# Hybrid encoder layer on one core: the second pair's weight sums by transfers, seams and last stage in another order, and a token tile's four sums on GpSimd

## The chip, the cores and the metric

One core of a Trainium2 chip runs the whole kernel. The metric is the device time of one execution in microseconds (us); lower is better. For the kernel before, three such times stand below, and beside them the time and the trace of one profiled execution.

## The reference

Two request groups, 512 and 256 tokens of width 1024, go through one encoder layer in float32:

```
h = x + token_mixer(rmsnorm(x, norm_mix))        # retention + HGRN2 branches, gates, w_out
h = h + conv_ffn(rmsnorm(h, norm_ffn))
y = rmsnorm(h, norm_final)

def conv_ffn(hn, w_ffn_in, conv_w, conv_b, w_ffn_down):
    u, v = jnp.split(hn @ w_ffn_in, 2, axis=-1)          # 1024 -> 2 x 2816
    uc = conv_b + sum over 3 taps of shifted u * conv_w  # along the tokens
    return (jax.nn.gelu(uc) * v) @ w_ffn_down            # 2816 -> 1024
```

The change lies in the last two fifths of the kernel: from the second RMSNorm through `conv_ffn` to the final norm.

## The kernel before, in words

**Precision and products.** Each float32 operand of a matmul is kept as two fp32r parts: "hi" (ScalarE copies and rounds, lines 747 and 763) and "lo" (VectorE subtracts hi from the source, lines 1280 and 1301). A product is three passes: hi by hi, hi by lo, lo by hi.

**Seven products per pair.** The feed-forward part multiplies by 2x2 blocks in Strassen-Winograd form: seven products instead of eight, named A11, A12, S2, S1, S3, A22 and S4 by the sum of blocks that each takes. On the token side the forms are sums of four blocks of a token tile: tiles 0 to 2 give the upper row of blocks, tiles 3 to 5 the lower. The four sums (S1 to S4) of tile pair c are made by `combine_tokens` (lines 412 to 421): for c = 0 by GpSimd (POOL), for c = 1 (the fifth token tile, tile 4) and c = 2 (tile 5) by VectorE. On the weight side a "pair" j is 2 x 128 x 1024 floats; pairs 0 to 21 are the columns of `w_ffn_in`, pairs 22 to 32 (here q0 to q10) the rows of `w_ffn_down`. A weight block or sum of one pair is a "piece" of 128x512. One product of pairs 0 to 21 is 12 matmuls of 128x384 (line 1815); one product of a down pair is 9 matmuls of 128x512 (line 1899).

**Weights.** SyncE (SP, lines 476, 479 and 482) loads pair j into one of two raw buffers (q10 has a third of its own) in three transfers: the first half of 512 KB (blocks B11 and B21), then B12 and B22 of 256 KB each. Each waits until the previous pair of that buffer has been split far enough; SP takes its list in order. GpSimd adds blocks to blocks by accumulating transfers from DRAM (`sum_weights`, line 364): S3 and S1 in place in the raw buffer, A22 on top of S2 in `tb`. S2 itself is an addition of two 128x512 tiles: for pair 1 by GpSimd (line 1541), for all later pairs by VectorE (`sum_three`, line 1276). Pair 0 has all its sums by GpSimd additions.

**Ring and order.** Pieces go through a ring of eight places. `ORD` is the order of all products on TensorE, `PLACE` the place of each piece; a place is free again when the product eight places back is done. `STAGES` has five stages: some pairs of `w_ffn_in` and then two (in the last stage three) down pairs; each stage ends with the products A22 and S4 of its last pair, and then come all products of its down pairs. ScalarE and VectorE keep an order written out by hand: `hi_upto(p)` and `lo_upto(p)` split all pieces up to place p, and stand between the copies of PSUM (`first_copy`, `second_copy`, `third_copy` on ScalarE, `join_first`, `join_last`, `join_third` on VectorE), the convolution (`centre`, `conv`), `gelu`, `gate`, `gate_sums` and the splitting of the gated values. So ScalarE splits up to six places ahead of a product's own place and VectorE five ahead. Product A22 of a pair waits for `third_copy`, its S4 for `join_third`; product S1 of the next pair waits for `join_last` of the pair before.

**Where the lines are.** The first two pairs are woven by hand with the forms of tiles 4 and 5 (list after `hi_upto(BASE + 3)` on ScalarE, and after `lo_upto(BASE + 3)` on VectorE). In the last stage the order on VectorE after the last S4 is: join, convolution of pair 21, pieces, gate, gate sums, gate splits, and then `down_sums` of A11, which adds three PSUM tiles to h. Product S2 of the down pairs waits for these, since it uses the same banks.

```
    return out + [(hi - 1, A22), (hi - 1, S4)]          # end of taken(): the seam of a stage
            for d, (lo, hi, qs) in enumerate(STAGES):
                ffn(lo, hi, d)
                down(hi, qs, d)
```

Of the kernel before, what the change touches and what calls it, by code (L numbers as in the profile page):

```python
# [101 lines left out]
for _d, (_lo, _hi, _qs) in enumerate(STAGES):  # L102
    for _f in taken(_lo, _hi) + [(down_pair(_q), _x) for _x in DOWN[_d] for _q in _qs]:
        ORD[_f], PLACE[_f], PIECES[_p], FREED[_p] = len(ORD), _p, _f, (True, len(ORD) + 1)
        _p += 1
# [116 lines left out]
def build(nc, x_s, x_p, units, pairs, vec, w_final, ident_d, masks_d, rot_d, strips_d, y_s, y_p):  # L222
    with ExitStack() as ctx:
# [84 lines left out]
        three_sum = sem("three_blocks_summed")  # L308
        pw_ld = [sem(f"pair_b12_loaded{b}") for b in range(3)]
# [10 lines left out]
        def source(i, x):  # L320

            r = raws[raw_of(i)]
            if i == 0 and x in FIRST:
                return FIRST[x]
            return {A11: r[:, 0, 0:PIECE], A12: r[:, 0, PIECE:UNIT], S4: r[:, 1, PIECE:UNIT], S3: r[:, 1, 0:PIECE],
                    S1: r[:, 0, 0:PIECE], S2: seconds[raw_of(i)], A22: seconds[raw_of(i)]}[x]

        FIRST = {S1: sums0[:, A22, 0, :, 2 * P:3 * P], S2: sums0[:, S4, 1, :, 2 * P:3 * P], A22: sums0[:, S4, 0, :, 2 * P:3 * P]}
# [16 lines left out]
        def sum_weights(pool, j, x):  # L345
# [7 lines left out]
            elif x == S1:  # L353
                pool.wait_ge(pu_ld[b], 16 * loads_of(j))
                pool.wait_ge(flo, ORD[j, A11] + 1)
                if j == 1:
                    pool.wait_ge(first_sum, 5)
                else:
# [69 lines left out]
        def _(sp):  # L428
# [35 lines left out]
            for j in SEQ:  # L464
# [14 lines left out]
                sp.dma_start(raws[b][:, 1, 0:PIECE], pairs[j, 1][:, 0:PIECE]).then_inc(pw_ld[b], 16)  # L479
                if prior is not None:  # L480
# [15 lines left out]
        def _(act):  # L496
# [235 lines left out]
            def hi_piece(i, x):  # L732
# [6 lines left out]
                elif x == S2 and i == 1:  # L739
                    act.wait_ge(first_sum, 5)  # L740
# [100 lines left out]
            hi_form(5, S1)  # L841
            hi_form(4, S2)
            hi_upto(BASE + 5)
            hi_form(5, S2)
            hi_form(4, S3)
            hi_form(5, S3)
            hi_upto(BASE + 6)
# [4 lines left out]
            second_copy(0)  # L852
# [7 lines left out]
            for d, (lo, hi, qs) in enumerate(STAGES):  # L860
                for i in range(lo, hi):
# [15 lines left out]
                    hi_upto(PLACE[i, S3] + 6)  # L877
                    if i > 0:
                        third_copy(i)
                    if i > lo and i < NF - 1:  # L880
# [45 lines left out]
        def _(dve):  # L926
# [440 lines left out]
            def gate_sums(i):  # L1367

                q = i // 2
                dve.tensor_tensor(GATE[S3], ge[:, 0:HALF], ge[:, HALF:T], ALU.subtract).then_inc(gs_done, 1)  # L1370
# [28 lines left out]
            combine_tokens(dve, 1, S1, s_done, 4)  # L1399
# [5 lines left out]
            combine_tokens(dve, 1, S2, s_done, 4)  # L1405
# [4 lines left out]
            combine_tokens(dve, 1, S3, s_done, 4)  # L1410
            combine_tokens(dve, 2, S3, s_last, 0)
            lo_upto(BASE + 6)
            lo_form(4, S3)
            lo_form(5, S3)
            combine_tokens(dve, 1, S4, s_done, 4)
# [11 lines left out]
            for d, (lo, hi, qs) in enumerate(STAGES):  # L1427
# [25 lines left out]
                if hi == NF:  # L1453
# [4 lines left out]
                    gate_lo(NF - 1, GATES[1:3])  # L1458
                    gate_sums(NF - 1)
                    gate_lo(NF - 1, GATES[3:])  # L1460
                for n, x in enumerate(DOWN[d]):
# [11 lines left out]
                    if n < 6:  # L1473
# [42 lines left out]
        def _(pool):  # L1516
# [19 lines left out]

            sum_weights(pool, 1, S3)
# [442 lines left out]
```

## Time and profile before

| what | us |
|---|---|
| median of 3 executions | 1253.89 |
| lowest and highest of them | 1251.87, 1253.98 |
| the profiled execution, its own time | 1251.73 |
| its span in the trace | 1249.9 |
| TensorE busy with matmuls | 1210.8 (97%) |
| VectorE, ScalarE, GpSimd busy | 810.6, 528.0, 97.7 |

The span runs from the first to the last recorded instruction; 1.8 us of the execution's own time lie around it. Places in the trace are microseconds from the start of the span. The feed-forward part begins at about 737 us.

### The profile page before, as it was taken

The page shows a single profiled execution, that of the slowest core. Times are in us where ns is not written, and L with a number is a line of the kernel's source. Part 1 is how long each engine was busy: PE and PEld are TensorE (multiplying, and loading weights), DVE is VectorE, ACT ScalarE, POOL GpSimd, SP SyncE. Part 2 cuts the span into 40 slices and gives each one's busy share as a digit, 9 for nine tenths or more (in the row PEclk, how much of TensorE's full clock was granted, in tenths as well). Part 3 has the DMA queues.
Part 4 walks back from the last instruction along what each step waited for, and adds up shares of the span by engine and source line. Part 5 has one row for each costly group of instructions (what it writes and reads, how often), then busy time and mean ns, then how long its engine had stood idle before and what let it go on. Part 6 is the DMA issues. An engine that isn't in the chain of part 4 may idle for free.

```text
span 1249.9 us, 18439 instructions
## 1 busy us (share of the span) xinstructions
PE 1210.8 (97%) x6989; PEld 1102.4 (88%) x6989; DVE 810.6 (65%) x1217; ACT 528.0 (42%) x832; POOL 97.7 (8%) x109
## 2 busy tenths in 40 slices
PE   5999999999999999999999996999999999999987
PEld 5999899999999998888888886989989989989975
DVE  7494586377368463223323497797896897897887
ACT  5353345245146242221222245553544635535654
POOL 0000000000000000000000131112112111121120
PEclk8999999999999999999999998999999999999999
DMA  4311111211111111212124124546556455465552
GB/s 173 137 35 51 64 51 37 77 34 50 34 63 50 34 51 60 76 51 67 56 78 178 42 65 96 123 102 163 118 120 135 113 124 127 110 152 123 142 99 101
DMA packets 41760, 111.31 MB, mean 89 GB/s; under 512 B 4576, under 2 KB 4832, under 8 KB 41696
## 3 DMA queue, kind: packets, MB, share of 16 engines
q1 hardware_dynamic: 27296, 83.90, 19.8%
q0 software_dynamic: 13824, 25.17, 12.7%
q10 hardware_dynamic: 576, 1.38, 0.3%
q8 instruction: 41, 0.67, 0.2%
q14 instruction: 23, 0.19, 0.1%
HBM read 107.28 MB, written 3.15 MB: 88 GB/s over the span
## 4 chain that ended last, share of the span: by engine, by line
PE 92%; DVE 4%; ACT 2%; DMA 1%; DVEq 1%; issue 1%; SPq 0%; ACTq 0%
PE ps L1572 44%; PE ps L1815 24%; PE ps L1899 11%; PE ps L1669 3%; PE ps L1609 3%; PE ps L1662 1%; PE ps L1679 1%; PE ps L1597 1%; DVE af L1301 1%; PE ps L1599 1%; PE ps L1554 1%; DMA tb<-in_pairs 0%; PE ps L1645 0%; DVE ring L1280 0%; PE ps L1650 0%
## 5 line engine op out<-in xcount | busy, mean ns | idle before, releaser
L1572 PE MATMUL ps<-hn,ring 128*128 128x256 f32 (+1 forms) x2544 | 461.8, 337 | 0.3 <-DVE hn L958 0.3
L1572 PEld LDWEIGHTS ps<-hn,ring 128*128 128x128 f32 x2544 | 387.6, 190 | 46.7 <-issue 0.7
L1815 PE MATMUL ps<-af,ring 128*128 128x384 f32 x1848 | 327.8, 337 | 14.5 <-DVE v L1332 4.7
L1815 PEld LDWEIGHTS ps<-af,ring 128*128 128x128 f32 x1848 | 322.1, 189 | 19.5 <-DVE af L1301 7.8
L1899 PE MATMUL ps<-ring,gf 128*128 128x512 f32 x693 | 160.3, 392 | 2.4 <-DVE h L1258 2.2
L929 DVE TENSOR_TENSOR ring<-raw,ring 128x1024 fp32r<-128x1024 f32 x68 | 83.2, 1224 | 119.2 <-ACT ring L504 114.8
L1899 PEld LDWEIGHTS ps<-ring,gf 128*128 128x128 f32 x693 | 131.0, 189 | 30.4 <-issue 3.2
L747 ACT ACTIVATE ring<-raw 128x512 fp32r<-128x512 f32 x164 | 96.2, 622 | 56.9 <-DMA raw<-in_pairs 47.1
L1280 DVE TENSOR_TENSOR ring<-raw,ring 128x512 fp32r<-128x512 f32 x164 | 107.7, 685 | 13.9 <-ACT ring L747 13.7
L553 ACT ACTIVATE sig<-ps 128x768 f32<-128x768 f32 x36 | 29.2, 812 | 179.9 <-PE ps L1572 179.9
L504 ACT ACTIVATE ring<-raw 128x1024 fp32r<-128x1024 f32 x68 | 71.6, 1055 | 28.7 <-PE ps L1572 10.3
L364 POOL DMA_DIRECT2D raw<-in_pairs x64 | 56.4, 911 | 309.9 <-DVE ring L1280 162.8
L1007 DVE TENSOR_TENSOR pt<-ps,strips 128x512 f32<-128x512 f32 (+1 forms) x48 | 28.5, 601 | 65.4 <-PE ps L1599 65.4
L1572 PE MATMUL ps<-gated,ring 128*128 128x512 f32 (+1 forms) x384 | 68.2, 337 | 0.0
L1572 PE MATMUL ps<-ring,merged 128*128 128x512 f32 x288 | 66.8, 391 | 0.1
L1572 PEld LDWEIGHTS ps<-gated,ring 128*128 128x128 f32 x384 | 59.6, 190 | 7.9
L1258 DVE TENSOR_TENSOR h<-ps,h 128x512 f32<-128x512 f32 x87 | 55.8, 686 | 12.9 <-PE ps L1572 7.8
L1572 PEld LDWEIGHTS ps<-ring,merged 128*128 128x128 f32 x288 | 53.6, 188 | 11.4 <-issue 0.5
L566 ACT ACTIVATE yc<-tree_k 128x768 f32<-128x768 f32 x28 | 25.7, 916 | 76.6 <-DVE tree_k L1094 41.5
L747 ACT ACTIVATE ring<-tb 128x512 fp32r<-128x512 f32 x64 | 39.5, 623 | 42.3 <-DVE tb L1276 20.4
L1526 POOL TENSOR_TENSOR sums<-raw 128x512 f32<-128x512 f32 x1 | 1.3, 1289 | 706.5 <-DMA raw<-in_pairs 706.5
L1280 DVE TENSOR_TENSOR ring<-tb,ring 128x512 fp32r<-128x512 f32 x64 | 43.7, 685 | 17.2 <-ACT ring L747 17.1
(169 smaller groups left out, 1221.2 us busy)
## 6 DMA issues: line engine op xcount, KB each, us to landing
raw<-in_units SPq DMA_DIRECT2D x68, 512.0 KB, 3.4
raw<-in_pairs SPq DMA_DIRECT2D x33, 512.0 KB, 4.0
raw<-in_pairs SPq DMA_DIRECT2D x66, 256.0 KB, 3.9
raw<-in_pairs POOLq DMA_DIRECT2D x64, 256.0 KB, 4.1
tb<-in_pairs POOLq DMA_DIRECT2D x32, 256.0 KB, 4.4
strips<-in_strips SPq DMA_DIRECT2D x4, 896.0 KB, 4.6
x_in<-in_x_s SPq DMA_DIRECT2D x4, 512.0 KB, 5.4
h<-in_x_s SPq DMA_DIRECT2D x1, 2048.0 KB, 7.8
```

The lines of the kernel that those rows point to most:

```text
L364: pool.dma_start(out, block, accum_op=ALU.add).then_inc(t_sum[x][b], 16)
L504: act.activation(ring[:, 2 * slot:2 * slot + 2, 0, :], pieces(raw[:, slot % 2, :]), ACT.Copy).then_inc(hi_split, 1)
L553: ins = act.activation(sig[:, u % 2, :], dense(u), ACT.Sigmoid)
L747: act.activation(place_of(i, x, 0), source(i, x), ACT.Copy).then_inc(fhi, 1)
L929: dve.tensor_tensor(ring[:, 2 * slot:2 * slot + 2, 1, :], pieces(raw[:, slot % 2, :]), ring[:, 2 * slot:2 * slot + 2, 0, :].bitcast(F32), ...
L1258: return dve.tensor_tensor(hs, ps[:, bank, :], hs, ALU.add).then_inc(h_up, 1)
L1280: dve.tensor_tensor(place_of(i, x, 1), source(i, x), place_of(i, x, 0).bitcast(F32), ALU.subtract).then_inc(flo, 1)
L1572: ins = pe.matmul(out, w if stationary_w else x, x if stationary_w else w, start=start and i == 0, stop=stop and i == 2)
L1609: ins = pe.matmul(ps[:, 6 + m // 4, col:col + 64], pt[:, (i % 4) * NS + c * P:(i % 4) * NS + (c + 1) * P], rv[:, m * P + 64 * a:m * P + 64 ...
L1669: ins = pe.matmul(out(c * P, P), yc[:, c * P:(c + 1) * P], facing(tree_q[:], what, c * P, P), start=True, stop=True)
L1815: ins = pe.matmul(ps[:, bank, 0:HALF], ring[:, p, a, k * P:(k + 1) * P], af[:, x, b, k, :], start=first and k == 0 and j == 0, stop=k == H ...
L1899: ins = pe.matmul(ps[:, down_bank(hi, x, t), :], gate_place(q, x, b)[:, t * P:(t + 1) * P], ring[:, p, a, :], start=q == q0 and j == 0 and ...
```

## The change

- `ORD` and `PLACE`: the first product of a stage's down pairs (A11 of its first down pair) moves ahead of the last two products (A22, S4) of the stage's last pair, in all five stages; TensorE's program follows.
- Pair 1: its S2 and A22 are no longer made by a GpSimd addition and an accumulating transfer late in the order. SP loads B11 into `tb` and B21 into `fourth` (a part of `gs`), 256 KB each, between pair 1's B12 and B22; GpSimd issues an accumulating transfer of the S3 tile into `tb` (which gives S2) and, when that has landed, one of `tb` into `fourth` (which gives A22). The wait of S1's sum for the GpSimd addition goes.
- The four `combine_tokens` of c = 1 move from VectorE to GpSimd, ahead of its first `sum_weights`.
- ScalarE's and VectorE's lists for the first two pairs are reordered where they were interleaved with these.
- Last stage: on ScalarE `third_copy` of pair 21 goes ahead of one `hi_upto`; on VectorE `down_sums` of A11 go ahead of the last pair's `gate_sums`.

```diff
--- before.py
+++ after.py
@@ -100,7 +100,8 @@
     FREED[_p] = (False, _p // 2 + 1)
 _p = 2 * U_D
 for _d, (_lo, _hi, _qs) in enumerate(STAGES):
-    for _f in taken(_lo, _hi) + [(down_pair(_q), _x) for _x in DOWN[_d] for _q in _qs]:
+    _up, _down = taken(_lo, _hi), [(down_pair(_q), _x) for _x in DOWN[_d] for _q in _qs]
+    for _f in _up[:-2] + _down[:1] + _up[-2:] + _down[1:]:
         ORD[_f], PLACE[_f], PIECES[_p], FREED[_p] = len(ORD), _p, _f, (True, len(ORD) + 1)
         _p += 1
 PLACES = _p
@@ -306,6 +307,7 @@
         pv_ld = [sem(f"pair_v_loaded{b}") for b in range(3)]
         fhi, flo, fdone, first_sum = sem("piece_hi"), sem("piece_lo"), sem("product_done"), sem("first_weights_combined")
         three_sum = sem("three_blocks_summed")
+        b11_ld, b21_ld, second_sum = sem("second_pair_b11_loaded"), sem("second_pair_b21_loaded"), sem("second_pair_three_summed")
         pw_ld = [sem(f"pair_b12_loaded{b}") for b in range(3)]
         t_sum = {x: [sem(f"weights{x}_summed{b}") for b in range(3)] for x in (S1, S3, A22)}
         s_done, s_last, fyhi, fylo = sem("tokens_combined"), sem("last_tokens_combined"), sem("forms_hi"), sem("forms_lo")
@@ -322,9 +324,12 @@
             r = raws[raw_of(i)]
             if i == 0 and x in FIRST:
                 return FIRST[x]
+            if i == 1 and x == A22:
+                return fourth
             return {A11: r[:, 0, 0:PIECE], A12: r[:, 0, PIECE:UNIT], S4: r[:, 1, PIECE:UNIT], S3: r[:, 1, 0:PIECE],
                     S1: r[:, 0, 0:PIECE], S2: seconds[raw_of(i)], A22: seconds[raw_of(i)]}[x]
 
+        fourth = gs[:].rearrange("p a n -> p (a n)")[:, 0:PIECE]
         FIRST = {S1: sums0[:, A22, 0, :, 2 * P:3 * P], S2: sums0[:, S4, 1, :, 2 * P:3 * P], A22: sums0[:, S4, 0, :, 2 * P:3 * P]}
 
         def place_of(i, x, a):
@@ -353,9 +358,7 @@
             elif x == S1:
                 pool.wait_ge(pu_ld[b], 16 * loads_of(j))
                 pool.wait_ge(flo, ORD[j, A11] + 1)
-                if j == 1:
-                    pool.wait_ge(first_sum, 5)
-                else:
+                if j > 1:
                     pool.wait_ge(three_sum, SEQ.index(j) - 1)
                 out, block = r[:, 0, 0:PIECE], v[:, 0:PIECE]
             else:
@@ -477,6 +480,9 @@
                 if prior is not None:
                     sp.wait_ge(flo, ORD[prior, S3] + 1)
                 sp.dma_start(raws[b][:, 1, 0:PIECE], pairs[j, 1][:, 0:PIECE]).then_inc(pw_ld[b], 16)
+                if j == 1:
+                    sp.dma_start(seconds[b], pairs[j, 0][:, 0:PIECE]).then_inc(b11_ld, 16)
+                    sp.dma_start(fourth, pairs[j, 0][:, PIECE:UNIT]).then_inc(b21_ld, 16)
                 if prior is not None:
                     sp.wait_ge(flo, ORD[prior, S4] + 1)
                 sp.dma_start(raws[b][:, 1, PIECE:UNIT], pairs[j, 1][:, PIECE:UNIT]).then_inc(pv_ld[b], 16)
@@ -737,7 +743,7 @@
                 elif i == 0:
                     act.wait_ge(first_sum, FIRST_SUMS.index(x) + 1)
                 elif x == S2 and i == 1:
-                    act.wait_ge(first_sum, 5)
+                    act.wait_ge(second_sum, 16)
                 elif x == S2:
                     act.wait_ge(three_sum, SEQ.index(i) - 1)
                 else:
@@ -839,17 +845,17 @@
             hi_upto(BASE + 4)
             first_copy(0)
             hi_form(5, S1)
+            hi_upto(BASE + 5)
             hi_form(4, S2)
-            hi_upto(BASE + 5)
             hi_form(5, S2)
+            hi_upto(BASE + 6)
             hi_form(4, S3)
             hi_form(5, S3)
-            hi_upto(BASE + 6)
+            second_copy(0)
             hi_form(4, A22)
             act.wait_ge(flo, ORD[0, S1] + 1)
             hi_form(5, A22)
             hi_upto(BASE + 7)
-            second_copy(0)
             hi_form(4, S4)
             third_copy(0)
             act.wait_ge(flo, ORD[0, A22] + 1)
@@ -874,9 +880,11 @@
                     if i > lo:
                         gelu(i - 1)
                     hi_upto(PLACE[i, S1] + 6)
-                    hi_upto(PLACE[i, S3] + 6)
+                    if i < NF - 1:
+                        hi_upto(PLACE[i, S3] + 6)
                     if i > 0:
                         third_copy(i)
+                    hi_upto(PLACE[i, S3] + 6)
                     if i > lo and i < NF - 1:
                         gate_hi(i - 1)
                 hi_upto(PLACE[hi - 1, A22] + 6)
@@ -1367,6 +1375,8 @@
             def gate_sums(i):
 
                 q = i // 2
+                if i == 1:
+                    dve.wait_ge(flo, ORD[1, A22] + 1)
                 dve.tensor_tensor(GATE[S3], ge[:, 0:HALF], ge[:, HALF:T], ALU.subtract).then_inc(gs_done, 1)
                 dve.wait_ge(g32_done, i + 1)
                 dve.wait_ge(gs_done, 4 * q + 1)
@@ -1396,23 +1406,19 @@
                     residual(3 * row + t, half, down_bank(hi, x, t), x in (S2, S3))
 
             lo_upto(BASE + 3)
-            combine_tokens(dve, 1, S1, s_done, 4)
             weigh2(5)
             combine_tokens(dve, 2, S1, s_last, 0)
             lo_upto(BASE + 4)
             lo_form(4, S1)
             lo_form(5, S1)
-            combine_tokens(dve, 1, S2, s_done, 4)
             combine_tokens(dve, 2, S2, s_last, 0)
             lo_upto(BASE + 5)
             lo_form(4, S2)
             lo_form(5, S2)
-            combine_tokens(dve, 1, S3, s_done, 4)
+            lo_upto(BASE + 6)
             combine_tokens(dve, 2, S3, s_last, 0)
-            lo_upto(BASE + 6)
             lo_form(4, S3)
             lo_form(5, S3)
-            combine_tokens(dve, 1, S4, s_done, 4)
             combine_tokens(dve, 2, S4, s_last, 0)
             lo_upto(BASE + 7)
             lo_form(4, A22)
@@ -1456,6 +1462,7 @@
                     lo_upto(PLACE[down_pair(qs[-1]), A11] + 5)
                     gate(NF - 1)
                     gate_lo(NF - 1, GATES[1:3])
+                    down_sums(d, hi, qs, A11, range(3))
                     gate_sums(NF - 1)
                     gate_lo(NF - 1, GATES[3:])
                 for n, x in enumerate(DOWN[d]):
@@ -1470,7 +1477,7 @@
                         elif n == 2:
                             gate_lo(hi - 1)
                         continue
-                    if n < 6:
+                    if 0 < n < 6:
                         down_sums(d, hi, qs, x, range(3))
                     if n == 2:
                         dve.wait_ge(fin_ld, 16)
@@ -1534,14 +1541,21 @@
             for x in SUMS:
                 combine_tokens(pool, 0, x, s_done, 0)
 
+            pool.wait_ge(y_done, NT + 5)
+            pool.wait_ge(fylo, FORMS.index((1, S4)) + 1)
+            for x in SUMS:
+                combine_tokens(pool, 1, x, s_done, 4)
             sum_weights(pool, 1, S3)
+            sum_weights(pool, 1, S1)
             b = raw_of(1)
-            pool.wait_ge(pu_ld[b], 16)
+            pool.wait_ge(b11_ld, 16)
             pool.wait_ge(t_sum[S3][b], 16)
-            pool.tensor_tensor(seconds[b], raws[b][:, 0, 0:PIECE], raws[b][:, 1, 0:PIECE], ALU.add).then_inc(first_sum, 1)
-            sum_weights(pool, 1, S1)
+            pool.dma_start(seconds[b], raws[b][:, 1, 0:PIECE], accum_op=ALU.add).then_inc(second_sum, 16)
+            pool.wait_ge(b21_ld, 16)
+            pool.wait_ge(second_sum, 16)
+            pool.dma_start(fourth, seconds[b], accum_op=ALU.add).then_inc(t_sum[A22][b], 16)
             for j, x in SUMMED:
-                if (j, x) not in ((1, S3), (1, S1)):
+                if j > 1:
                     sum_weights(pool, j, x)
 
 
@@ -1871,16 +1885,15 @@
                         pe.wait_ge(fylo, FORMS.index((5, S3)) + 1)
                     pe.wait_ge(p12_cp, i + 1)
                     product(i, S3, bank, False)
-                pair_end(hi - 1)
-                pair_end2(hi - 1)
-
-            def down(hi, qs, d):
+            def down(hi, qs, d, products):
 
                 order, base, q0, q1 = DOWN[d], down_base(d), qs[0], qs[-1]
                 for n, x in enumerate(order):
                     last = d == len(STAGES) - 1 and n == 6
                     steps = [(q, t) for t in range(3) for q in qs] if last else [(q, t) for q in qs for t in range(3)]
                     for q, t in steps:
+                        if (n > 0 or q > q0) == (products == "first"):
+                            continue
                         if t == 0:
                             pe.wait_ge(flo, ORD[down_pair(q), x] + 1)
                             pe.wait_ge(g_lo, gate_form(q, x))
@@ -1906,7 +1919,10 @@
 
             for d, (lo, hi, qs) in enumerate(STAGES):
                 ffn(lo, hi, d)
-                down(hi, qs, d)
+                down(hi, qs, d, "first")
+                pair_end(hi - 1)
+                pair_end2(hi - 1)
+                down(hi, qs, d, "others")
 
 
 def _tables():
```

## Rows read from the trace of the kernel before

**Rows 1.** Part 1 of the page: busy us (share of the span) xinstructions

```profile
PE 1210.8 (97%) x6989; PEld 1102.4 (88%) x6989; DVE 810.6 (65%) x1217; ACT 528.0 (42%) x832; POOL 97.7 (8%) x109
```

**Rows 2.** Windows: us; busy PE, PEld, DVE, ACT, POOL; PEclk; DMA share; GB/s

```profile
737.00:772.00 35.00, 24.07 (x134) 22.05 (x132) 26.94 (x44) 16.74 (x33) 6.87 (x7) 0.96 0.47 121
```

**Rows 3.** PE's timeline: start us, us, line, xcount [idle before <-releaser]

```profile
762.58 4.43 PE L1815 MATMUL ps<-af,ring 128*128 128x384 f32 x24 [1.05 <-DVE af L1301]
771.67 18.65 PE L1815 MATMUL ps<-af,ring 128*128 128x384 f32 x94 [4.66 <-DVE v L1332]
...
789.81 32.26 PE L1815 MATMUL ps<-af,ring 128*128 128x384 f32 x184
```

**Rows 4.** Windows of PE alone: us, busy, PEclk, DMA share, GB/s

```profile
772.00:774.00 2.00, 2.00 (x7) 0.50 0.71 123
```

**Rows 5.** ACT's timeline around 770 us

```profile
769.80 0.63 ACT L747 ACTIVATE ring<-tb 128x512 fp32r<-128x512 f32 x1 [7.26 <-DMA tb<-in_pairs]
```

**Rows 6.** POOL's timeline from 722 us

```profile
722.00 1.73 POOL L418 TENSOR_TENSOR hy<-hy 128x512 f32<-128x512 f32 x1
...
741.07 1.01 POOL L364 DMA_DIRECT2D raw<-in_pairs  x1 [15.64 <-DMA raw<-in_pairs]
745.30 1.48 POOL L1541 TENSOR_TENSOR tb<-raw 128x512 f32<-128x512 f32 x1 [3.21 <-DMA raw<-in_pairs]
...
763.90 0.89 POOL L364 DMA_DIRECT2D tb<-in_pairs  x1 [5.18 <-DVE ring L1280]
```

**Rows 7.** PE's timeline at the first seam

```profile
822.66 4.43 PE L1815 MATMUL ps<-af,ring 128*128 128x384 f32 x24 [0.58 <-ACT v L799]
```

**Rows 8.** PE's timeline in the last stage

```profile
1189.62 4.46 PE L1815 MATMUL ps<-af,ring 128*128 128x384 f32 x24 [1.25 <-ACT v L799]
1193.91 12.44 PE L1899 MATMUL ps<-ring,gf 128*128 128x512 f32 x54
1208.51 26.41 PE L1899 MATMUL ps<-ring,gf 128*128 128x512 f32 x108 [2.15 <-DVE h L1258]
```

**Rows 9.** DVE's timeline from 711 us

```profile
711.38 1.23 DVE L1294 TENSOR_TENSOR hy<-ps,vecs 128x1024 f32<-128x1024 f32 x1 [0.23 <-PE ps L1554]
...
719.73 1.16 DVE L1314 TENSOR_SCALAR hxn<-h,stat 128x1024 f32<-128x1024 f32 x1
...
722.51 3.46 DVE L1301 TENSOR_TENSOR af<-sums,af 128x512 fp32r<-128x512 f32 x2
...
740.36 0.76 DVE L1314 TENSOR_SCALAR hxn<-h,stat 128x1024 f32<-128x1024 f32 x1
741.21 1.29 DVE L1280 TENSOR_TENSOR ring<-raw,ring 128x512 fp32r<-128x512 f32 x2
...
745.55 2.39 DVE L1301 TENSOR_TENSOR af<-hy,af 128x512 fp32r<-128x512 f32 x2
...
771.07 0.55 DVE L1332 TENSOR_TENSOR v<-ps,mid 128x384 f32<-128x384 f32 x1
```

**Rows 10.** DMA issues by line: xcount, KB each, median us to landing

```profile
raw<-in_pairs POOLq DMA_DIRECT2D x64, 256.0 KB, 4.1
...
h<-in_x_p SPq DMA_DIRECT2D x1, 1024.0 KB, 10.4
```

**Rows 11.** DVE's timeline in the last stage

```profile
1182.44 0.69 DVE L1280 TENSOR_TENSOR ring<-raw,ring 128x512 fp32r<-128x512 f32 x1
...
1185.79 1.29 DVE L1280 TENSOR_TENSOR ring<-raw,ring 128x512 fp32r<-128x512 f32 x2
...
1194.11 0.56 DVE L1332 TENSOR_TENSOR v<-ps,mid 128x384 f32<-128x384 f32 x1 [2.08 <-PE ps L1815]
```

**Rows 12.** SP's timeline in the last stage

```profile
1184.01 0.43 SPq L479 DMA_DIRECT2D raw<-in_pairs  x1
```

**Rows 13.** ACT's timeline in the last stage

```profile
1188.04 1.15 ACT L747 ACTIVATE ring<-raw 128x512 fp32r<-128x512 f32 x2 [1.28 <-DMA raw<-in_pairs]
```

**Rows 14.** POOL's timeline in the last stage

```profile
1189.03 1.76 POOL L364 DMA_DIRECT2D raw<-in_pairs  x2 [14.62 <-DMA raw<-in_pairs]
```

## Prediction

> **What bounds the kernel now.** I read part 1 of the page first: TensorE is busy 97% of the span [rows 1]. Only what shortens its work or its idle time moves the end, and the change removes no matmul. So I went through TensorE's idle time, by windows and then by its timeline. The densest is the 35 us in which the feed-forward part starts: busy 24.07 of 35.00, so 10.9 us idle [rows 2], in six waits, of which the last is the longest: 4.66 us in front of product S1 of pair 1, for VectorE's `join_last` [rows 3]. It costs more than its length: behind it the granted clock stood at 0.50, the lower of its two levels (1.2 GHz) [rows 4], and 94 matmuls took 18.65 us, against 184 in 32.26 us later [rows 3]: 0.198 and 0.175 us each, 2.2 us in all. The timelines of ScalarE and GpSimd name the cause: `join_last` stands in VectorE's list behind the piece A22 of pair 1; ScalarE sat 7.26 us until its transfer had landed, at 769.80 [rows 5], and GpSimd had issued that only at 763.90, once piece S2 was split [rows 6].
>
> The rest is small. At the end of each of the first four stages TensorE waits 0.58 us for `third_copy` (the first of four equal waits) [rows 7]. In the last stage it waits 1.25 us there and 2.15 us for `down_sums` of A11, and then runs 108 matmuls in 26.41 us where 54 took 12.44 before: 0.245 against 0.230, 1.5 us lost to the clock [rows 8].
>
> **The change, part by part. Start.** *The fifth tile's sums.* VectorE loses four sums. An addition of 128x512 with both inputs in SBUF takes 0.69 us and lets the next start after 0.60 (two take 1.29) [rows 9]: 2.4 us less. GpSimd's own addition at 745.30 goes too [rows 6]; beside it two subtractions of VectorE took 2.39 instead of 1.29 [rows 9]: 1.1 less. Against this stand four new GpSimd sums from about 739.6, just ahead of the scaling at 740.36, to 746. While GpSimd added at 722.00 it took 1.73 [rows 6], and VectorE's two subtractions took 3.46, 1.13 more each; the scaling took 1.16 against 0.76 alone; an operation that reads PSUM was not stretched (1.23) [rows 9]. Behind 739.6 VectorE has the scaling (740.36), two pieces (741.21) and then the PSUM read of tile 5: 0.4 + 1.1 + 1.1 = 2.6 us more. Net work: 3.5 - 2.6 = 0.9 less. Bounds: nothing collides, 3.5 less; a fourth operation is hit, 0.2 more.
>
> The port rule of the Trainium skill (SBUF — State Buffer, Who interferes with whom) says that a VectorE instruction with two SBUF inputs contends with a GpSimd instruction that reads SBUF, that whoever holds the pair holds it for the whole instruction, and that one with a single SBUF input stays clear. By that rule, the trace agrees: 1.73 where both inputs lie in SBUF, 1.23 for the PSUM read. By it more of the list could be hit than I count; that is rival C.
>
> *The lists.* In the window VectorE was idle 35.0 - 26.94 = 8.1 us [rows 2]; some 4 are the wait for the transfer, the other 4 mostly waits for ScalarE's copies. The new lists let ScalarE split a piece before the forms that wait for sums, and `second_copy` before a form. Following both lists, I find about 1.5 of the 4 gone (bounds 0 and 4). So product S4 of pair 0, now at 762.58 [rows 3], starts at 762.6 - 0.9 - 1.5 = 760.2.
>
> *Pair 1's sums.* GpSimd now issues the S3 transfer after its four sums, at 746.1 instead of 741.07 [rows 6]. That one landed at 745.3, where the addition that waited for it started: 4.2 us. So S3 is there at 750.3; then come two linked transfers from SBUF to SBUF, a kind the trace does not show. The nearest rows: GpSimd's 256 KB accumulating transfers from DRAM, 4.1 us median, and as the far bound the longest landing, 10.4 us [rows 10]. I take 4.3, as size and issuer are the same: S2 at 754.7, A22 at 759.0. ScalarE asks for S2 at 758.3 and for A22 at about 760.5; both are hidden, with 1.5 us to spare at the second. SP's two extra loads (736 to 738) are hidden too: nothing needs pair 1's B22 before 763. The transfer for pair 2's S3 now queues behind, at 755.5, landing at 760; VectorE asks at 762.4. Hidden.
>
> What is late next? From the start of S4, TensorE has two products, 4.4 us (24 matmuls in 4.43). VectorE has two joins, five pieces, one sum and `join_last` itself: 3 x 0.5 + 6 x 0.6 = 5.1. So the wait of 4.66 becomes 0.7, a gain of 3.9 to which the earlier start adds 2.4. With so short a wait the clock should stay up: 2.2 more (bound 0). Start: 2.4 + 3.9 + 2.2 = 8.5 us.
>
> **Seams.** The moved product needs nothing recent and takes 12.44 / 6 = 2.07 us [rows 8]; `third_copy` and `join_third` need 1.2 together. Four waits of 0.58 go: 2.3 us. In these stages the later place of S4 delays only work with slack.
>
> **Last stage.** Here I find a cost that the order brings. `lo_upto` walks by places, and piece S4 of pair 21 is one place later. Before, VectorE split it at 1182.44, ahead of the convolution of pair 20; now it comes with the pair at 1185.79 [rows 11], done at 1186.4 instead of 1183.05. SP's transfer of q9's B22 waits for this piece, and q10's three are queued behind it: the second of them, issued at 1184.01 [rows 12], moves to 1187.4. Two engines need q10's loads. ScalarE's split that waited for the first one until 1188.04 [rows 13] moves to 1191.4, and `third_copy` of pair 21 stands behind it: A22 can start at 1192.4. S3 ended at 1188.37 and the moved product covers 2.07, so a wait of 2.0 takes the place of 1.25. And GpSimd, which waited for q10's B12 until 1189.03 and then issued q10's and q9's S3 [rows 14], issues them 3.4 later, q9's landing at 1193.3 + 4.6 = 1197.9 (4.6 lies between the median of 4.1 and the 5.0 from 1184.01 to 1189.03). `sum_three` of q9 needs it, and now stands ahead of `join_last` of pair 21, which before ran at 1194.11 [rows 11]. From there the list is unchanged: sum, piece, join, gate split, convolution, sum and copy, GELU, gate, two splits, 8.7 us, so q10's A12 form is ready at 1206.6. TensorE asks for it at 1188.4 + 2.1 + 2.0 + 4.4 + 4 x 2.07 = 1205.1: a wait of 1.5. Product S2 then starts at 1208.7, since the A11 sums are no longer behind the gate sums; before, it started at 1208.51 [rows 8]. So 1.25 + 2.15 turn into 2.0 + 1.5. Behind it A12's sums are now last in the list: either S1 waits 1.0 or the clock costs the same 1.5 as before. Net 0, bounds -1.0 and +2.
>
> **Sum.** 8.5 + 2.3 + 0 = 10.8 us: the profiled execution's 1251.73 becomes 1240.9. The median of the runs shown lies 2.2 above that execution, their lowest 0.1; I put the forecast half way, 1242.0.
>
> **Rivals.**
> - B: the last stage gives back what its waits held, 1.25 + 2.15 + 1.5 = 4.9 more: 1237. For it: the edits aim at both waits. Against: the chain through piece S4, SP and q10's loads, read from [rows 11 to 14].
> - C: GpSimd's sums hold VectorE longer. If each of the four stops it for a whole 1.73 us, that is 6.9 instead of 2.6, 4.3 later: 1246. For it: the stretched pairs [rows 9]. Against: one of the operations in that stretch reads PSUM. The Trainium skill's lock rule (SBUF — State Buffer) is this mechanism.
> - D, slower: the three linked transfers of pair 1. At 10.4 us each [rows 10], A22 lands at 746.1 + 31.5 = 777.6, and S1 of pair 1 starts 1.9 later as now, at 779.5 instead of 771.67: 7.8 lost against 2.3 won at the seams, own time 1257, on the median's side 1258. It decides from 8.7 us a transfer (no gain), and 9.5 for slower by 0.2%. Against: 64 accumulating transfers of this size have a median of 4.1.
> - E: in the last stage the late loads cost 3 us more than they give: 1245.
>
> **How the numbers follow.** A (the sum) 0.50, with its own range 1239.5 to 1244.5; B 0.18; C 0.20; E 0.07; D 0.05. The range takes in A, most of B and of C: 1235.5 to 1247.5. About 0.2% (2.5 us) is what a measurement of this kernel can tell from no change. A, B, C and E all gain more: 0.95, of which I take 0.01 off, since C, E and a slow transfer can come together; that and D make same 0.03 and slower 0.03.
>
> **What would show it.** Right: S1 of pair 1 starts near 765.5 with a wait under 1 us and no stretch at 0.50 behind it; VectorE's two pieces near 741.5 take about 3.4; the four seams have no wait; in the last stage SP issues q10's loads near 3.4 us later against the last S3, A22 of pair 21 still waits, and VectorE's `sum_three` waits for a transfer ahead of the last `join_last`. Wrong: A22's transfer landing after 761, a clock that falls in the start all the same, or q10's loads no later than now.

## The result, and the profile after

| what | us |
|---|---|
| before, median of 7 executions | 1253.58 (1250.55 to 1254.67) |
| changed, median of 7 executions | 1248.06 (1246.70 to 1249.91) |
| ratio, 95% interval | 0.9962 (0.9951 to 0.9973) |
| the profiled execution: own time, span | 1248.06, 1246.3 |

By the medians the change is faster by 5.5 us, 0.4%; the ratio makes it 4.8 us. The forecast was 1242.0 with a range of 1235.5 to 1247.5: the direction was right, the size was half of the 11.6 us forecast, and the time lies just above the range.

**The start.** TensorE's timeline of the changed kernel, against [rows 3]:

```profile
748.97 4.79 PE L1829 MATMUL ps<-af,ring 128*128 128x384 f32 x24 [0.97 <-DVE af L1309]
...
760.79 4.40 PE L1829 MATMUL ps<-af,ring 128*128 128x384 f32 x24 [0.61 <-DVE af L1309]
765.75 48.32 PE L1829 MATMUL ps<-af,ring 128*128 128x384 f32 x276 [0.56 <-DVE v L1340]
```

Product S1 of pair 1 starts at 765.75 instead of 771.67, behind a wait of 0.56 instead of 4.66. The 276 matmuls that follow take 0.175 us each on average, where [rows 3] had 0.198 for the first 94: the clock did not fall. VectorE and GpSimd behind this:

```profile
740.69 1.12 DVE L1322 TENSOR_SCALAR hxn<-h,stat 128x1024 f32<-128x1024 f32 x1
741.90 3.29 DVE L1288 TENSOR_TENSOR ring<-raw,ring 128x512 fp32r<-128x512 f32 x2
745.11 1.21 DVE L1302 TENSOR_TENSOR hy<-ps,vecs 128x1024 f32<-128x1024 f32 x1
```

```profile
739.97 1.29 POOL L415 TENSOR_TENSOR hy<-hy 128x512 f32<-128x512 f32 x1 [14.21 <-DVE hy L1302]
...
744.60 1.74 POOL L424 TENSOR_TENSOR hy<-hy 128x512 f32<-128x512 f32 x1
746.28 1.92 POOL L367 DMA_DIRECT2D raw<-in_pairs  x2
750.96 0.87 POOL L1553 DMA_DIRECT2D tb<-raw  x1 [2.76 <-DMA raw<-in_pairs]
756.50 0.89 POOL L1556 DMA_DIRECT2D gs<-tb  x1 [4.68 <-DMA tb<-raw]
```

The scaling beside GpSimd's sums takes 1.12 us and the two pieces 3.29, where they take 0.76 and 1.29 alone [rows 9], and the PSUM read is not stretched: what the prediction had counted. The first transfer from SBUF to SBUF took longer than assumed (4.9 against 4.3), the second less (3.3 against 4.3). These are the two rows of the DMA issues (queue, count, size, us to landing):

```profile
tb<-raw POOLq DMA_DIRECT2D x1, 256.0 KB, 4.9
gs<-tb POOLq DMA_DIRECT2D x1, 256.0 KB, 3.3
```

**The seams.** TensorE from the end of the second stage to that of the third, changed kernel, and below it the two starts of a stage before:

```profile
847.30 54.47 PE L1829 MATMUL ps<-af,ring 128*128 128x384 f32 x312
901.61 2.24 PE L1912 MATMUL ps<-ring,gf 128*128 128x512 f32 x9
903.69 4.35 PE L1829 MATMUL ps<-af,ring 128*128 128x384 f32 x24
907.88 10.40 PE L1912 MATMUL ps<-ring,gf 128*128 128x512 f32 x45
918.52 16.62 PE L1912 MATMUL ps<-ring,gf 128*128 128x512 f32 x72 [0.25 <-DVE h L1266]
934.98 54.45 PE L1829 MATMUL ps<-af,ring 128*128 128x384 f32 x312
```

```profile
855.53 54.48 PE L1815 MATMUL ps<-af,ring 128*128 128x384 f32 x312
...
943.46 54.48 PE L1815 MATMUL ps<-af,ring 128*128 128x384 f32 x312
```

The wait of 0.58 [rows 7] is gone, but a wait of 0.25 stands further on, ahead of product S1, for a sum of VectorE. A stage lasts 87.68 us instead of 87.93: a seam gave 0.25.

**The last stage.** TensorE, against [rows 8]:

```profile
1110.36 69.03 PE L1829 MATMUL ps<-af,ring 128*128 128x384 f32 x396
1179.23 2.25 PE L1912 MATMUL ps<-ring,gf 128*128 128x512 f32 x9
1183.71 4.45 PE L1829 MATMUL ps<-af,ring 128*128 128x384 f32 x24 [2.23 <-ACT v L805]
1188.00 2.25 PE L1912 MATMUL ps<-ring,gf 128*128 128x512 f32 x9
1192.13 22.29 PE L1912 MATMUL ps<-ring,gf 128*128 128x512 f32 x90 [1.88 <-DVE gf L1394]
1217.13 14.12 PE L1912 MATMUL ps<-ring,gf 128*128 128x512 f32 x54 [2.72 <-DVE h L1266]
1231.49 6.37 PE L1912 MATMUL ps<-ring,gf 128*128 128x512 f32 x27 [0.24 <-DVE h L1265]
```

The last stage's products end 127.5 us after 1110.36; before it was 122.2 us (from 1119.33 to 1241.53). So 5.3 us are lost here. Three waits, 2.23 + 1.88 + 2.72 = 6.8 us, stand for the two of before, 1.25 + 2.15 = 3.4: 3.4 more. And in this stage the clock fell twice, behind the second and the third wait, where it fell once before. TensorE alone in two windows (us, busy, granted clock, DMA share, GB/s):

```profile
1194.00:1196.00 2.00, 2.00 (x7) 0.50 0.20 38
...
1218.00:1220.00 2.00, 2.00 (x6) 0.50 0.00 0
```

Behind the third wait 54 matmuls took 14.12 us, against 12.44 at the full clock [rows 8]: 1.7 us. Behind the second, 90 took 22.29 where 20.7 would be their time at the full clock: 1.6, about what the one fall of before cost. The chain by which the loads come late is the one forecast. SP, changed kernel: q9's B22, then the first two of q10's three, of which the second is the one at 1184.01 in [rows 12]:

```profile
1177.53 0.33 SPq L488 DMA_DIRECT2D raw<-in_pairs  x1
1177.90 0.43 SPq L479 DMA_DIRECT2D raw<-in_pairs  x1
1178.38 0.43 SPq L482 DMA_DIRECT2D raw<-in_pairs  x1
```

Against the start of the last stage's 396 matmuls that transfer is issued at +68.0 instead of +64.7. ScalarE waits 4.87 us for q10's first load, and the last `third_copy` (line 805), on which A22 waits, stands behind that split:

```profile
1182.65 0.63 ACT L753 ACTIVATE ring<-raw 128x512 fp32r<-128x512 f32 x1 [4.87 <-DMA raw<-in_pairs]
1183.19 0.47 ACT L805 ACTIVATE v<-ps 128x384 f32<-128x384 f32 x1
```

And VectorE:

```profile
1189.76 0.69 DVE L1284 TENSOR_TENSOR tb<-raw 128x512 f32<-128x512 f32 x1 [3.48 <-issue]
...
1190.97 0.55 DVE L1340 TENSOR_TENSOR v<-ps,mid 128x384 f32<-128x384 f32 x1
...
1212.51 1.89 DVE L1485 TENSOR_TENSOR hw<-h,wfin 128x512 f32<-128x512 f32 x3
...
1216.30 1.89 DVE L1266 TENSOR_TENSOR h<-ps,h 128x512 f32<-128x512 f32 x3
```

It waits 3.48 us with `sum_three` of q9 ahead of the last join (1190.97). The row names no releaser, but the sum needs q9's S3, which GpSimd issued at 1184.1 and which landed 5.6 us later. From the join to the sums of S1 (1216.30), on which product S4 waits, VectorE's list has less than 1 us of idle time. Counted from the start of the stage's 396 matmuls, the join comes 5.8 us later than before (at +80.6 instead of +74.8), the list behind it is 1.9 us shorter (25.3 instead of 27.2), and so the sums of S1 begin 3.9 later. That VectorE sets this stretch was not in the prediction.

### The profile page after: what moved, and what is told of

It is laid out like the page before. It is cut to its first block, busy times and chain, and to the rows that moved or that the text cites. A ratio compares the mean times of both kernels' runs of the same rounds, so it can differ in the third digit from the quotient of the medians.

```text
span 1246.3 us, 18443 instructions
## 1 busy us (share of the span) xinstructions
PE 1211.9 (97%) x6989; PEld 1101.8 (88%) x6989; DVE 808.2 (65%) x1213; ACT 528.4 (42%) x832; POOL 103.5 (8%) x113
## 4 chain that ended last, share of the span: by engine, by line
PE 89%; DVE 6%; DVEq 1%; ACT 1%; issue 1%; DMA 1%; SPq 0%; POOL 0%; ACTq 0%
PE ps L1586 44%; PE ps L1829 23%; PE ps L1912 10%; PE ps L1683 3%; PE ps L1623 3%; PE ps L1676 1%; DVE ring L1288 1%; PE ps L1693 1%; PE ps L1611 1%; DVE h L1266 1%; DVE af L1309 1%; PE ps L1613 1%; DMA raw<-in_pairs 1%; DVE gf L1394 0%; PE ps L1568 0%
## 5 line engine op out<-in xcount | busy, mean ns | idle before, releaser
L1912 PE MATMUL ps<-ring,gf 128*128 128x512 f32 x693 | 164.4, 396 | 5.8 <-DVE h L1266 3.7
L1354 DVE SCALAR_TENSOR_TENSOR cb<-u,vecs,cb 128x511 f32<-128x511 f32 x88 | 50.2, 612 | 1.6
```

The costliest lines, as they stand in the source:

```text
L1354: ins = dve.scalar_tensor_tensor(out=cs, in0=u2[:, i % 2, c0 + frm:c0 + frm + w - 1], scalar=vecs[:, V_CONV + tap * NF + i:V_CONV + tap * ...
L1912: ins = pe.matmul(ps[:, down_bank(hi, x, t), :], gate_place(q, x, b)[:, t * P:(t + 1) * P], ring[:, p, a, :], start=q == q0 and j == 0 and ...
```

## The experiments

Experiments 1 to 4, 5 to 8 and 9 to 12 form three groups, each with the kernel before beside it (medians 1253.35, 1253.12 and 1253.26). Times are medians of 4 to 6 runs (11 in experiment 12). Where two ratios have intervals that overlap for the most part, the times alone do not tell the kernels apart, and the reading rests on the traces. Where an expectation names the changed kernel, it is the one at 1248.1.

**1. The last stage put back** (`e1_last_old`):

```diff
+SEAMS = [0, 1, 2, 3]
...
-    for _f in _up[:-2] + _down[:1] + _up[-2:] + _down[1:]:
+    for _f in _up[:-2] + _down[:1] + _up[-2:] + _down[1:] if _d in SEAMS else _up + _down:
...
-                    if i < NF - 1:
-                        hi_upto(PLACE[i, S3] + 6)
+                    hi_upto(PLACE[i, S3] + 6)
                     if i > 0:
                         third_copy(i)
-                    hi_upto(PLACE[i, S3] + 6)
...
-                    down_sums(d, hi, qs, A11, range(3))
...
```

> The changed kernel with its last stage as before (order of the last stage, ScalarE's third copy and VectorE's sums put back; the four earlier seams and the start stay changed). Changed kernel: 1248.1, before: 1253.6. Theory 1 (in the last stage piece S4 of pair 21 comes one place later, SP's loads of q10 and all behind them come late: 5.3 us lost) and theory 2 (the sums of A11 moved ahead of the gate sums make VectorE late) both give 1248.1 - 5.3 = 1242.8. Theory 3 (the start did not really win 8 us, one profiled execution misleads) gives about 1247 to 1248.

1243.78, ratio to before 0.9925 (0.9912 to 0.9938). The last stage's edits cost 4.3 us in the times; theory 3 falls. Theories 1 and 2 are not told apart here.

**2. q9's last load behind q10's** (`e2_loads_first`):

```diff
-                sp.dma_start(raws[b][:, 1, PIECE:UNIT], pairs[j, 1][:, PIECE:UNIT]).then_inc(pv_ld[b], 16)
+                for k in () if j == held else (j, held) if j == down_pair(LAST_Q) else (j,):   # held = q9
+                    ...
+                    sp.dma_start(raws[raw_of(k)][:, 1, PIECE:UNIT], ...).then_inc(pv_ld[raw_of(k)], 16)
```

> The changed kernel, but SP issues q9's last load (B22, which waits for piece S4 of pair 21) behind q10's three loads instead of ahead of them; nothing else differs. Theory 1: q10's loads go out right behind q9's second one, about 5 us earlier; no wait of ScalarE for q10 ahead of the last third copy, no wait of VectorE ahead of the last join; the waits of 2.23, 1.88 and 2.72 us in the last stage go nearly whole, and the low clock with them: 1248.1 - 7 - 3 = 1238. Theory 2: the third wait (2.7 us, for sums of VectorE) stays, and the time is 1243 to 1245.

1244.64, ratio 0.9936 (0.9923 to 0.9949): 3.4 under the changed kernel, where theory 1 said 10. The profiled execution is one of the fastest (1242.91; the others reach 1248.27), and in it the last stage lasts 121.8 us, 5.7 less than in the changed kernel. TensorE's timeline shows what went and what stayed:

```profile
1181.81 4.35 PE L1831 MATMUL ps<-af,ring 128*128 128x384 f32 x24
1185.99 2.25 PE L1914 MATMUL ps<-ring,gf 128*128 128x512 f32 x9
1188.55 12.84 PE L1914 MATMUL ps<-ring,gf 128*128 128x512 f32 x54 [0.31 <-DVE gf L1396]
1202.13 8.49 PE L1914 MATMUL ps<-ring,gf 128*128 128x512 f32 x36 [0.74 <-DVE ring L1290]
1213.58 12.49 PE L1914 MATMUL ps<-ring,gf 128*128 128x512 f32 x54 [2.96 <-DVE h L1268]
```

The first wait is gone and the second is 0.31, so late loads were their cause. A new wait of 0.74 stands ahead of S2 of q10, and the third, ahead of S4, is 2.96. The time lies in the range of theory 2, with the first two waits gone as theory 1 had it: the loads were a cause, and something on VectorE holds S4 besides.

**3. The start alone** (`e3_start_only`: the kernel before with the diff's parts on pair 1 and tile 4 only).

> The kernel before with the start alone changed (pair 1's sums by transfers, tile 4's four sums on GpSimd, the lists of the first two pairs); all seams and the last stage as before. The traces say 8.2 us of gain in the start, by both theories on the last stage: 1253.6 - 8.2 = 1245.4. Theory 3: 1250 or more.

1244.66, ratio 0.9930 (0.9917 to 0.9942): 8.7 us. The four seams are then the step from here to experiment 1, 0.9 us in the medians, which is inside the intervals; the traces give 0.25 for each of the four.

**4. The last stage alone** (`e4_last_only`: the kernel before with the order of the last stage and the two list edits).

> The kernel before with the last stage alone changed (order of its products, third copy and sums of A11); start and the four earlier seams as before. Theories 1 and 2: 1253.6 + 5.3 = 1258.9, slower. If the loss in the last stage hangs on the shifted start or on the other seams, about 1254.

1256.34, ratio 1.0032 (1.0020 to 1.0044): slower by 3.0 us in the medians (4.0 by the ratio), so the edit is a loss by itself too. It is less than the 5.3 expected: in its profile the waits are 1.56, 1.57, 0.76 and 2.95, and 54 matmuls behind the last take 12.49 us, so the clock does not fall there.

**5. The two list edits without the order** (`e5_last_lists`: experiment 1 with third copy and sums of A11 ahead again). Here the VectorE theory got its first test.

> The changed kernel with the order of the last stage's products as before, but with its two edits of the lists kept (third copy of pair 21 ahead, sums of A11 ahead of the gate sums). To be held against the same kernel without these two edits, 1243.8. Theory V (between the last join and the sums of S1 VectorE's list is full, 27.2 us in the trace with 0.46 idle, so it sets the last stage and TensorE's waits inside it are free): the wait of 2.15 us ahead of S2 goes but comes back ahead of S4; 1242 to 1243, all of it from the earlier third copy and a clock that stays up. Rival T (TensorE's waits are the cost, as the prediction counted them): 1243.8 - 1.2 - 2.15 - 1.5 = 1239.

1243.21, ratio 0.9926 (0.9912 to 0.9939): 0.6 under experiment 1, no difference that the times can show, and 4 us above what rival T said. Against the changed kernel, from which it differs by the order of the last stage alone, it is 4.9 faster: the order is the loss, the two list edits are not, and theory 2 of experiment 1 falls. TensorE's timeline:

```profile
1182.79 6.01 PE L1830 MATMUL ps<-af,ring 128*128 128x384 f32 x24 [2.25 <-ACT v L806]
1188.64 24.76 PE L1913 MATMUL ps<-ring,gf 128*128 128x512 f32 x108
1216.38 12.53 PE L1913 MATMUL ps<-ring,gf 128*128 128x512 f32 x54 [2.98 <-DVE h L1267]
```

The 2.15 ahead of S2 in [rows 8] is gone (108 matmuls run through), and 2.98 stands ahead of S4 instead: theory V in its main point. The clock is not as theory V said: it stays up behind S2, but this profiled execution is the slowest of its runs (1245.73), and in it 24 matmuls behind the wait of 2.25 take 6.01 us instead of 4.4.

**6. Work taken off VectorE's list** (`e6_lists_weigh`):

```diff
-                    if n == 2:
+                    if n == 3:
                         dve.wait_ge(fin_ld, 16)
                         for t in range(3):
                             dve.tensor_tensor(hw[:, t, early(t)], h[:, t, early(t)], wfin[:, early(t)], ALU.mult).then_inc(weighed, 1)
-                    elif n == 3:
...
```

> As e5_last_lists, and VectorE's three products with the final norm's weights (1.8 us, needed only at the end) moved from ahead of the sums of S1 to behind them. Theory V: the sums of S1 come 1.8 us earlier, time 1.3 to 2 below e5_last_lists. Rival T: no change.

1241.02, ratio 0.9905 (0.9890 to 0.9920): 2.2 under experiment 5, and the wait ahead of S4 fell from 2.98 to 1.17, by the 1.8 us taken off:

```profile
1211.89 12.52 PE L1912 MATMUL ps<-ring,gf 128*128 128x512 f32 x54 [1.17 <-DVE h L1267]
```

From the last join to the sums of S1 VectorE took 27.2 us before (1194.11 to 1221.35), 26.7 in experiment 5, 24.9 here. Rival T, which said no change, falls.

**7. Tile 4's sums back on VectorE** (`e7_tile_on_vector`: experiment 1, with `combine_tokens(dve, 1, ...)` where they were and GpSimd's four gone).

> The changed kernel with its last stage as before (1243.8) and tile 4's four sums back on VectorE, pair 1's sums still by transfers. The prediction priced the move at 2.4 us less work on VectorE against 2.6 us of stretched instructions: 1243.8 within 0.7 here. If the stretching is dearer in the end, about 1242; if VectorE's own work is what counts, about 1246.

1241.45, ratio 0.9908 (0.9893 to 0.9923): 2.3 under experiment 1; the slowest run here (1241.87) is faster than the fastest there (1242.99). So the move of these sums, beside pair 1's transfers, is a loss. GpSimd in this kernel, and VectorE in experiment 1:

```profile
741.20 1.01 POOL L368 DMA_DIRECT2D raw<-in_pairs  x1 [15.44 <-DMA raw<-in_pairs]
...
746.03 0.86 POOL L1551 DMA_DIRECT2D tb<-raw  x1 [2.38 <-DMA raw<-in_pairs]
753.48 0.89 POOL L1554 DMA_DIRECT2D gs<-tb  x1 [6.58 <-DMA tb<-raw]
754.01 1.26 POOL L368 DMA_DIRECT2D raw<-in_pairs  x1
```

```profile
763.97 0.69 DVE L1283 TENSOR_TENSOR tb<-raw 128x512 f32<-128x512 f32 x1 [0.75 <-DMA raw<-in_pairs]
```

Two things come together. The forms are ready earlier: product S4 of pair 0 starts at 759.90, against 761.06 in experiment 1, of which 0.3 is the shift of the two traces (pair 0's first product starts at 737.70 and 737.97), so 0.9. And GpSimd, free of the sums, issues pair 2's S3 at 754.0 (757.9 in experiment 1, where `sum_three` of pair 2 waited 0.75 for it, ahead of `join_last`). In the profiles of experiments 1, 2, 3, 5, 6, 8 and 9 S1 of pair 1 waits 1.26 to 2.21 us, behind a wait of `sum_three` of 0.64 to 1.56; here, and in experiments 10 and 11, S1 waits 0.56. The two together are 1.7 of the 2.3 us.

**8. The convolution behind the sums of A12 at the seams** (`e8_seam_conv`: experiment 1, conv, gate and gate split of a stage's last pair each one step later).

> The changed kernel with its last stage as before (1243.8), and in the first four stages VectorE's convolution of the stage's last pair one step later, behind the sums of A12 instead of ahead of them (gate and gate split each one step later too). Theory: the seams gave 0.25 instead of 0.58 each because these sums are late by 0.24 for product S1; with them ahead the four waits go: 1242.6. Rival: the wait of 0.24 is always there between a product's last sum and the next product, no change.

1242.57, ratio 0.9923 (0.9909 to 0.9936): 1.2 under experiment 1 in the medians, but with intervals that nearly coincide; the trace decides. All 117 matmuls behind a seam run without a wait, and a stage lasts 87.12 us (934.88 to 1022.00) instead of 87.68, which is 0.56 less and so more than the wait of 0.25 itself; why it is more is not shown:

```profile
908.32 26.72 PE L1910 MATMUL ps<-ring,gf 128*128 128x512 f32 x117
934.88 54.45 PE L1827 MATMUL ps<-af,ring 128*128 128x384 f32 x312
```

The loss at the seams was the sum behind the convolution, and the rival falls.

**9. New order in the last stage, with loads and list mended** (`e9_loads_weigh`: the changed kernel, SP's order `SEQ[:-2] + [SEQ[-1], SEQ[-2]]`, and the weights' products as in experiment 6).

> The changed kernel (new order in the last stage too), with q10's loads issued ahead of all of q9's, and the three products with the final norm's weights behind the sums of S1. Theory: the new order costs only through the late loads and VectorE's full list. With q10 loaded in time VectorE splits and sums q9 ahead of the last join without a wait, so its list behind the join is 1.2 us shorter than in e6_lists_weigh (1241.0) and A22 of pair 21 has no wait: 1239 to 1240. Rival (the new order is dear in the last stage in itself): 1242 or more.

1240.47, ratio 0.9895 (0.9880 to 0.9910): 7.6 under the changed kernel. It lies 0.5 above the 1239 to 1240 of the theory and 1.5 below the rival's 1242, and the trace speaks for the theory. TensorE's waits in the last stage are now 0.61 and 1.11, with none at A22. The new order is no loss once the loads are in time; against the old order with the same list (experiment 6) it is worth 0.6 in the medians, which the spreads do not tell from nothing. (The profiled execution, 1243.54, is the slowest of the four: in it S1 of pair 1 waits 2.21.)

**10 and 11. Both versions with all that helped** (`e10_best_old`, old order; `e11_best_new`, new order).

> e6_lists_weigh (old order in the last stage, both list edits, the weights' products later) with tile 4's sums on VectorE and the convolution at the seams behind the sums of A12. The single gains were 2.3 and 1.2 us: 1241.0 - 3.5 = 1237.5.

> e9_loads_weigh with tile 4's sums on VectorE and the convolution at the seams behind the sums of A12: its time less 3.5, so 1235.5 to 1236.5 if the theory on the last stage holds.

1237.15, ratio 0.9870 (0.9855 to 0.9885), and 1236.81, ratio 0.9866 (0.9851 to 0.9882). Both beat the kernel before by 16 us and the changed one by 11. The parts add up nearly as expected: the first is 0.35 below its forecast, the second 0.3 above its range. Between the two orders the difference is 0.3 us, with runs that do not overlap (1237.09 to 1237.72, 1236.62 to 1236.94).

**12. Tile 4's sums alone on GpSimd** (`e12_tile_alone`).

> The kernel before (1253.1) with tile 4's four sums moved to GpSimd and nothing else. By the price of e7_tile_on_vector (2.3 us dearer on GpSimd) it should be slower, 1254.5 to 1255.5, since the forms come later and with them the piece S2 of pair 1 on which the long transfer waits. By the prediction's price (2.4 us less work against 2.6 of stretched instructions) 1253.1 within 0.7.

1250.77, ratio 0.9982 (0.9973 to 0.9991): faster by 2.5, and neither expectation had it. Without the transfers GpSimd still makes pair 1's S2 by an addition. In the kernel before that addition, at 745.30, stretched two subtractions of VectorE by 1.1 us [rows 9]. Here it comes at 750.00 and stretches nothing: two subtractions at 749.54 take 1.29 and a sum at 750.75 takes 0.68, while the addition itself takes 2.59 us instead of 1.48. The forms come 1.5 us earlier (S4 of pair 0 at 761.10), piece S2 with them, and the transfer is issued at 762.42 instead of 763.90:

```profile
761.10 4.40 PE L1819 MATMUL ps<-af,ring 128*128 128x384 f32 x24 [1.09 <-DVE af L1305]
770.09 25.12 PE L1819 MATMUL ps<-af,ring 128*128 128x384 f32 x128 [4.58 <-DVE v L1336]
```

The same move wins 2.5 us alone and loses 2.3 beside the other. A reason that fits, but that no run isolates: with the transfers the addition is gone in either case, so the 1.1 us of stretching that the move saves alone cannot be saved a second time, while the chain of transfers queues behind the sums. The lists of the first two pairs also differ between the two comparisons, and the two profiled executions differ by only 0.3 us (1251.46 here, 1251.73 before), so the traces do not account for the whole 2.5.

## Why the prediction was wrong, point by point

- **Start** (forecast 8.5 us; 8.7 in experiment 3). Near in each step of the changed kernel's profile: S1 at 765.75 (forecast near 765.5), the remaining wait 0.56 (0.7), the two stretched pieces 3.29 (3.4), the clock up; S4 of pair 0 starts at 760.79 (760.2). The transfers were sized 4.3 and 4.3 and took 4.9 and 3.3. That the total agrees within 0.2 is in part luck: from pair 0's first product to the end of the 276 matmuls the traces give 8.3 us (changed) and 7.6 (experiment 3). The step "Hidden" for pair 2's S3 was right in the first profile and wrong in seven of the experiments' profiles, where S1 of pair 1 waits 1.3 to 2.2 us: the first of the two transfers, behind which that S3 is issued, took 5.3 to 6.7 us in them, and S3 itself landed 5.3 us after its issue even in the changed kernel's profile (4.5 counted). The net of the tile sums' move was counted on VectorE alone; of the 0.9 gained, 1.1 came from GpSimd's addition, which the transfers remove anyway, so the move by itself was priced at 0.2 lost. Experiment 7 measured 2.3 lost. The 1.5 us put on the new lists were not tested by themselves.
- **Seams** (forecast 2.3; 0.9 in the medians of experiments 3 and 1). The waits of 0.58 went. The failing step is the sentence that in these stages the later place of S4 "delays only work with slack": the sums of A12, behind the convolution in VectorE's list, come 0.25 late for product S1. Experiment 8 shows it.
- **Last stage** (forecast 0, bounds -1.0 and +2; a loss of 5.3 us in the trace, 4.3 in the times of experiment 1). This is the step that failed: "Net 0, bounds -1.0 and +2". Its first half was right: q10's loads 3.3 us later (forecast 3.4), a wait of 2.23 (2.0) at A22, VectorE's wait ahead of the last join, and experiment 2 shows the cause. The second wait came three products earlier than I put it, at A11 of q10 and not at A12 of q10, since the gate split for A11 of q10 stands behind the same join: 1.88 (1.5). The join itself was late by more than counted, as q9's S3 took 5.6 us to land (4.6). What the sum left out is the third. I followed VectorE's list as far as the A12 sums, and behind them allowed "either S1 waits 1.0 or the clock costs the same". But the list is full up to the sums of S1, which a late join moves whole: 2.72 us ahead of S4, and a second fall of the clock, 1.7 us. Experiments 5 and 6 show that this list is the bound. In the medians the last stage (4.3) and the seams (2.3 - 0.9 = 1.4) make 5.7 of the 6.1 us by which the time missed the forecast.
- **The rivals.** B (the last stage gives its waits back, 4.9) is what the two list edits would have had to do, and experiment 5 shows why they can't: the wait moves from S2 to S4. E had the right place for the loss but only 3 us of it. C was at 1246, near the time measured, by a mechanism that did not happen: the stretching was 2.4 us (2.6 counted), so that nearness is luck. D did not happen; no transfer of the chain took over 7.1 us in any profile.

The page's port rule (the Trainium skill, SBUF — State Buffer, Who interferes with whom) held where I used it: two SBUF inputs stretched, a PSUM read not. But I had put it too widely: the page keeps an instruction with one SBUF input clear only outside the modes that use both ports, and the scaling, a TENSOR_SCALAR of h, was stretched (1.12 us against 0.76); whether it ran in such a mode no trace here shows. Which side pays depends on the moment: in experiment 12 GpSimd's addition took 2.59 us and VectorE's work beside it its usual time.

## What to carry to other kernels

- Before a wait of the bounding engine is counted as gain, follow the list of the engine that ends it until that list is idle again. If it is full up to a later release, the wait only moves there; what counts is when that list starts and how much stands in it.
- When an order is changed by one place, look at everything that counts in it. Here one piece that was split 3.3 us later held a load at the head of an in-order queue, and three loads behind it that had nothing to do with it.
- Moving work to a free engine is priced by what is queued there behind it too, and here the price changed sign with the other edits: measure such a move with and without them.

## What the runs showed of the hardware

An accumulating transfer of 256 KB from SBUF to SBUF landed 4.9 (changed kernel) to 7.1 us (experiment 11) after its issue for `raw` into `tb`, and 3.3 to 4.1 for `tb` into `gs` (3.3 in eight of the eleven profiles that have them). The first kind was issued while an accumulating transfer from DRAM, pair 1's S1, was on its way; why it is slower stays open. That S1 transfer itself, issued 0.7 us behind S3's, landed after 7.1 us in the changed kernel and 8.9 in experiment 9, while S3's took 4.1 in both.

In experiment 2 q10's first load was issued 5.1 us earlier than in the changed kernel (at 1173.25 against 1177.90, with the last stage starting at 1110.85 against 1110.36), but ScalarE got it only 3.8 us earlier (1179.32 against 1182.65). It ran beside q9's loads, which fits, though no run isolates it; in the window around it the DMA queues moved 312 GB/s (us; busy PE, PEld, DVE, ACT, POOL; PEclk; DMA share; GB/s):

```profile
1176.00:1180.00 4.00, 4.00 (x25) 3.96 (x24) 3.41 (x7) 2.33 (x5) 0.00 (x0) 1.00 0.86 312
```

With q10's loads ahead of q9's (experiment 9) it was there when ScalarE asked for it.
